# The large activations of a two-block transformer move by 64 bytes in SBUF

## The chip, the cores and the metric

The kernel runs on one core of a Trainium2 chip. The metric is the device time of one execution in microseconds (us), the median of several runs. The engines are TensorE (PE, with its weight loads shown apart as PEld), VectorE (DVE), ScalarE (ACT), GpSimd (POOL) and SyncE (SP), which here issues the large DMAs.

## The reference, cut to what matters

Two blocks of two layers each act on one sequence of 256 tokens by 1024 channels, all in float32. What takes the time are plain products of the activations with large weights:

```python
# block 1, layer l
proj = x @ w_in                      # 1024 x 2560; then attention and an mLSTM
g_a, g_m = jnp.split(jax.nn.sigmoid(x @ w_gate + b_gate), 2, axis=-1)
merged = g_a * (y_a @ w_br_a) + g_m * (y_m @ w_br_m)
y = merged @ w_o
x = layer_norm(ALPHA * x + y, ...)
y = swiglu(x, ffn_w13, ffn_w2)       # layer 0, hidden width 2816
y = moe_ffn(x, ...)                  # layer 1: 8 experts of width 3584, 2 per token
# block 2, layer l
p = rms_norm(x, g) @ w_in            # then a conformer convolution, block attention, gated linear attention
x = x + jnp.concatenate([y_a, y_b, y_c], axis=-1) @ w_out
u = causal_depthwise_conv(rms_norm(x, g) @ ffn_w_up, ffn_conv_w, ffn_conv_b)
x = x + (jax.nn.silu(u[..., :D_FF]) * u[..., D_FF:]) @ ffn_w_down
```

## The kernel before

Each weight unit is 1 MB (128 partitions by 2048 floats). SP loads units into `raw`, a ring of six. ScalarE rounds a unit into `w_hi` (type float32r, line 1452) and VectorE writes the rest, raw minus w_hi, into `w_lo` (line 1885); both are rings of three. Activations are split in the same way: `xT_hi`/`xT_lo` (x transposed, 8 chunks of 128 channels by 256 tokens), `yA`, `yM` (outputs of the mixers' branches), `hT` (hidden of block 1's layers), `h2` (hidden of block 2's), `xg` (tokens gathered for an expert). `product` (lines 705 to 709) makes three matmuls of it: hi·hi on L707, hi·lo on L708, lo·hi on L709. In the profile's names the operand that streams comes first, then the one that is loaded as weights: `ps<-xT_hi,w_hi` streams xT against loaded weights, `ps<-w_hi,xT_hi` the other way round.

Two helpers call it most. `project_T` gives the result transposed: it loads 128 x 128 pieces of the weights and streams 256 tokens of xT, 16 products, so 48 matmuls, per unit. `project_tok` loads pieces of xT and streams 256 columns of weights, 48 matmuls per unit too. Feed-forward steps are two `project_T` units and one down product, in which hT (or h2) is loaded and 512 columns of weights stream (24 matmuls). The experts load xg and hT and stream 512 columns. Block 2's `w_out` loads yA or yM and streams 512 columns. In mixer 1 (one per layer of block 1) stand 14 `project_T` units, 8 `project_tok` units (four of them the out projection w_o) and 4 branch units that stream yA or yM; in mixer 2 (block 2) 6 and 5, and 4 of `w_out`. There the depthwise convolution runs beside them, partly on POOL. `busy_while_norm` keeps PE running through a norm with products of yA_hi with itself that nobody reads (L776).

The order of each engine's instructions is written out by hand. What this change is about is where tiles lie. `sb` allocates them one behind the other in each partition and pads a tile whose size isn't a multiple of 64 bytes; scopes that have ended give their space to the next. In the built program `raw` starts at byte 16512 of a partition, which is 128 modulo 256; `raw`, `w_hi` and `w_lo` are multiples of 256 long, so all three lie at 128. `x_gap` (16 floats) then puts x, xT_hi, xT_lo, yA, yM and the statistics behind them at 192. `hT_gap` (48 floats) puts hT and xg at 128, and h2 comes to lie at 128 without a gap of its own.

Of the kernel before, what the change touches and what calls it, by code (L numbers as in the profile page):

```python
# [30 lines left out]
P = 128  # L31
# [181 lines left out]
def build(nc, A, out):  # L213

    ctx = ExitStack()
    with ctx:
        def sb(name, shape, dt=F32, scope=None, pad=True):

            t = (scope or ctx).enter_context(nc.sbuf_tensor(name, shape, dt))
            size = int(np.prod(shape[1:])) * (2 if dt == BF16 else 4)  # L220
            short = -size % LINE // ROUND * ROUND
            if pad and short:
                (scope or ctx).enter_context(nc.sbuf_tensor(name + "_pad", [P, short // 4], F32))
            return t
# [7 lines left out]
        raw = sb("raw", [P, RAW, UW])  # L232
        w_hi = sb("w_hi", [P, SPL, UW], F32R)
        w_lo = sb("w_lo", [P, SPL, UW], F32R)
        sb("x_gap", [P, 16])
        x = sb("x", [P, TT, D])
        xT_hi = sb("xT_hi", [P, KC, S], F32R)
        xT_lo = sb("xT_lo", [P, KC, S], F32R)
# [22 lines left out]
        def const_tile(name, group, scope=None):  # L261
            t = sb(name, [P, sum(group.values())], scope=scope)
            at = 0
            for n, w in group.items():
                K[n] = t[:, at:at + w]
                at += w
            return t
# [4 lines left out]
        with ExitStack() as b1:  # L272
# [53 lines left out]
            with ExitStack() as s:  # L326
                sa = sb("sa", [P, 2, HALF], scope=s)
                hf = sb("hf", [P, 2, HALF], scope=s)
                sb("hT_gap", [P, 48], scope=s)
                hT_hi = sb("hT_hi", [P, 2, 2, S], F32R, scope=s)  # L330
                hT_lo = sb("hT_lo", [P, 2, 2, S], F32R, scope=s)
                xg_hi = sb("xg_hi", [P, KC, P], F32R, scope=s)
                xg_lo = sb("xg_lo", [P, KC, P], F32R, scope=s)

                slot_of = sb("slot_of", [P, TT, 2 * E_N + 1], scope=s, pad=False)
                gate_of = sb("gate_of", [P, TT, 2 * E_N + 1], scope=s, pad=False)
                pick = sb("pick", [P, TT, P], scope=s)
                put = sb("put", [P, TT, P], scope=s)
                eo = sb("eo", [P, D], scope=s)
                er = sb("er", [P, D], scope=s)  # L340
                y_sum = sb("y_sum", [P, TT, D], scope=s)
                xr = sb("xr", [P, D], scope=s)
                token_of = sb("token_of", [P, 1], I32, scope=s, pad=False)
                share = sb("share", [P, 2, TT], scope=s, pad=False)
                which = sb("which", [P, 2, TT], I32, scope=s, pad=False)
                lg8 = sb("lg8", [E_N, S], scope=s)
                lg = sb("lg", [P, TT, E_N], scope=s)
                cmp2 = sb("cmp2", [P, 2, TT, E_N * E_N], scope=s)
                rt = sb("rt", [P, 6, TT, E_N], scope=s)
                valid, vals, same = [cmp2[:, 0, :, 2 * E_N * i:2 * E_N * (i + 1)] for i in range(3)]  # L350
        with ExitStack() as b2:
            cst2 = const_tile("cst2", CONST2, b2)
            cols2 = sb("cols2", [P, 252], scope=b2)
            with ExitStack() as s:
                rows2 = sb("rows2", [P, 3, P], scope=s)
            egT = sb("egT", [P, 2, S], scope=b2)
            with ExitStack() as s:
                xn = sb("xn", [P, TT, D], scope=s)
            st8 = sb("st8", [P, NCH, 2, GDV], scope=b2)
            with ExitStack() as m2:  # L360
                avT = sb("avT", [P, 2, CW - 1 + S], scope=m2)
                agT = sb("agT", [P, 2, S], scope=m2)
                cvT = sb("cvT", [P, 2, S], scope=m2)
                qcT = sb("qcT", [P, 2, S], scope=m2)
                kcT = sb("kcT", [P, 2, S], scope=m2)
                vc = sb("vc", [P, TT, GH * GDV], scope=m2)
                rt2 = sb("rt2", [P, TT, GH * GDV], scope=m2)
                w16 = sb("w16", [P, KC, 16], scope=m2)
                laT = sb("laT", [P, 2, S], scope=m2)
                cumT = sb("cumT", [P, 2, S], scope=m2)  # L370
                dec = sb("dec", [P, 2, NCH], scope=m2)
                atT = sb("atT", [P, GH, TT, P], scope=m2)
                qbT = sb("qbT", [P, 2, S], scope=m2)
                kbT = sb("kbT", [P, 2, S], scope=m2)
                with ExitStack() as s:
                    gT = sb("gT", [16, S], scope=s)
                    wg = sb("wg", [16, 2 * P], scope=s)
                vb = sb("vb", [P, TT, HB * HDB], scope=m2)
                with ExitStack() as s:
                    kdz = sb("kdz", [P, TT * 2, 2, P], scope=s)  # L380
                    w16_hi = sb("w16_hi", [P, KC, 16], F32R, scope=s)
                    w16_lo = sb("w16_lo", [P, KC, 16], F32R, scope=s)
                sb0 = sb("sb0", [P, HB, P], scope=m2)
                sb1 = sb("sb1", [P, HB, S], scope=m2)
                with ExitStack() as s:
                    qgm = sb("qgm", [P, 2, TT, 4, P], scope=s)
                pT2 = sb("pT2", [P, 2, 3, P], scope=m2)
                oc = sb("oc", [P, TT, GH * GDV], scope=m2)
            with ExitStack() as s:
                u_a = sb("u_a", [P, 2, 2, 2 + S], scope=s)  # L390
                u_g = sb("u_g", [P, 2, 2, 2 + S], scope=s)
                c_a = sb("c_a", [P, 2, 2, S], scope=s)
                c_g = sb("c_g", [P, 2, S], scope=s)
                h2f = sb("h2f", [P, 2, HALF], scope=s)
                h2_hi = sb("h2_hi", [P, 2, 2, S], F32R, scope=s)
                h2_lo = sb("h2_lo", [P, 2, 2, S], F32R, scope=s)

# [2326 lines left out]
```

How the kernel before makes its waits and increments, by code:

```python
        @block.sync  # L421
# [1 line left out]
            def load(u, src, width):  # L423
                slot = u.const % RAW
                sp.wait_ge(S_.lo_ready, u.value(plus=1))
                dst = raw[:, slot, 0:width].rearrange("p (k n) -> p k n", k=src.shape[1])
                sp.dma_start(dst, src).then_inc(raw_landed[slot], 16)
# [53 lines left out]
            def store_out(item, rows_of):  # L482
                sp.wait_ge(S_.eo_ready, item.value(plus=2))
                sp.dma_start(rows_of, eo[:]).then_inc(S_.eo_stored, 16)
# [40 lines left out]
                    load(u + (22 + n), columns(A["w_o"][L], c0, 256)[:, k0:k0 + depth, :], depth * 256)  # L526
                if L == 0:
                    feed_forward(Count(MIX1_UNITS), A["ffn_w13"][0], A["ffn_w2"][0], DENSE_STEPS)
                else:
                    for n in range(4):
                        load(Count(MOE_UNIT0 + n), expert_up(0, 0, n // 2, n % 2), UW)
                    for j in range(1, EARLY):
                        expert_step(Count(0), 0, 0, j)
                    expert_pass(0)
            sp.wait_ge(S_.extra_ready, 1)
            extra = sp.value_load(extra_sb[0:1, 0:1], min_val=0, max_val=1)
            with sp.If(extra == 1):
                expert_step(Count(E_N), 0, E_N - 1, 0)
# [17 lines left out]
            for h in range(2):
                sp.wait_ge(S_.result_ready, h + 1)
                sp.dma_start(out[0].rearrange("(t p) d -> p t d", p=P)[:, :, h * HALF:(h + 1) * HALF],
# [894 lines left out]
            def used(u):  # L1455
                act.wait_ge(S_.unit_used, u.value(plus=SPL + 1))
```

## Time and profile before

| | us |
|---|---|
| median of 3 runs | 2210.59 (2210.38 to 2212.41) |
| the profiled execution | 2208.81 |
| its span | 2207.0 |
| PE busy in it | 2163.2 (98%) |
| DVE busy | 1729.4 (78%) |
| ACT busy | 1333.5 (60%) |
| POOL busy | 265.1 (12%) |

The span runs from the first to the last instruction. Matmuls are pipelined, so their busy times overlap: what one costs is the time from its start to the next one's start. Times in the timeline are given to a hundredth of a us, so an interval is taken over a stretch of many matmuls.

### The profile page before, as it was taken

Reading aid. Unit: us, or ns where it says so; the run is one execution under the profiler, and the core shown is the slowest. Engines: PE = TensorE matmul, PEld = TensorE weight load, DVE = VectorE, ACT = ScalarE, POOL = GpSimd, SP = SyncE. Lnnn points to the kernel's source line nnn. Section 1 sums busy time; section 2 is a strip of 40 time slices with the busy share of each in tenths; the row PEclk is TensorE's granted clock in tenths of the full one; section 3 lists DMA queues with packets and bytes.
Section 4 is the critical chain, followed back from the end, with each engine's and each line's share of the span. In section 5 each row is a group of like instructions: output and inputs, shape, how many; then the busy total and the mean of one; then the engine's idle time right before and its main releaser. Section 6 shows DMA issues by size and latency. Waiting matters only on the chain.

```text
span 2207.0 us, 35000 instructions
## 1 busy us (share of the span) xinstructions
PE 2163.2 (98%) x13541; PEld 1921.2 (87%) x13541; DVE 1729.4 (78%) x1734; ACT 1333.5 (60%) x1226; POOL 265.1 (12%) x207
## 2 busy tenths in 40 slices
PE   8999999999999999999999999999998999999998
PEld 8899999999988888888888888787897999888997
DVE  5557545656788888888888888989788877798776
ACT  5644434464477777777777777776556444646444
POOL 2000000100000000000000000115293000590000
PEclk9999999999999999999999999999999999999999
DMA  9445655744599999999999999999733555434551
GB/s 300 148 136 176 208 187 190 246 125 152 191 330 368 380 373 386 384 371 389 375 381 374 383 376 381 357 380 365 237 127 122 191 178 202 138 128 158 183 200 47
DMA packets 309656, 569.57 MB, mean 258 GB/s; under 512 B 10323, under 2 KB 146245, under 8 KB 309489
## 3 DMA queue, kind: packets, MB, share of 16 engines
q1 hardware_dynamic: 303792, 548.53, 70.2%
q0 software_dynamic: 5776, 19.85, 2.8%
q8 instruction: 58, 0.95, 0.2%
q14 instruction: 30, 0.24, 0.0%
HBM read 562.56 MB, written 10.50 MB: 260 GB/s over the span
## 4 chain that ended last, share of the span: by engine, by line
PE 84%; POOL 5%; DVE 4%; ACT 2%; POOLq 2%; issue 2%; DVEq 1%; DMA 1%; ACTq 0%; SPq 0%
PE ps L707 26%; PE ps L709 26%; PE ps L708 26%; POOL agT L689 3%; POOLq L688 2%; DVE w_lo L1885 2%; POOL tap L683 2%; PE ps L1149 1%; ACT w_hi L1452 1%; PE ps L923 0%; DMA xr<-rows,token_of 0%; PE ps L758 0%; PE ps L915 0%; PE ps L1132 0%; PE ps L769 0%
## 5 line engine op out<-in xcount | busy, mean ns | idle before, releaser
L1885 DVE TENSOR_TENSOR w_lo<-raw,w_hi 128x2048 fp32r<-128x2048 f32 x518 | 1196.1, 2317 | 281.3 <-ACT w_hi L1452 278.5
L1452 ACT ACTIVATE w_hi<-raw 128x2048 fp32r<-128x2048 f32 x518 | 986.5, 1909 | 307.2 <-PE ps L709 298.9
L707 PE MATMUL ps<-xT_hi,w_hi 128*128 128x256 f32 (+1 forms) x1712 | 483.7, 283 | 6.5 <-DVE xT_lo L1916 3.5
L708 PE MATMUL ps<-xT_lo,w_hi 128*128 128x256 f32 (+1 forms) x1712 | 477.9, 279 | 0.0
L709 PE MATMUL ps<-xT_hi,w_lo 128*128 128x256 f32 (+1 forms) x1712 | 477.9, 279 | 0.0
L707 PE MATMUL ps<-w_hi,xg_hi 128*128 128x512 f32 x896 | 356.3, 398 | 4.3 <-DVE w_lo L1885 4.3
L709 PE MATMUL ps<-w_hi,xg_lo 128*128 128x512 f32 x896 | 349.9, 391 | 0.0
L708 PE MATMUL ps<-w_lo,xg_hi 128*128 128x512 f32 x896 | 349.0, 390 | 0.0
L707 PEld LDWEIGHTS ps<-xT_hi,w_hi 128*128 128x128 f32 (+1 forms) x1712 | 319.9, 187 | 11.9 <-issue 5.9
L708 PEld LDWEIGHTS ps<-xT_lo,w_hi 128*128 128x128 f32 (+1 forms) x1712 | 319.4, 187 | 1.4
L709 PEld LDWEIGHTS ps<-xT_hi,w_lo 128*128 128x128 f32 (+1 forms) x1712 | 320.2, 187 | 0.3
L707 PE MATMUL ps<-w_hi,hT_hi 128*128 128x512 f32 x536 | 209.9, 392 | 1.3 <-DVE hT_lo L2371 0.8
L709 PE MATMUL ps<-w_hi,hT_lo 128*128 128x512 f32 x536 | 208.8, 390 | 0.0
L708 PE MATMUL ps<-w_lo,hT_hi 128*128 128x512 f32 x536 | 208.6, 389 | 0.0
L707 PEld LDWEIGHTS ps<-w_hi,xg_hi 128*128 128x128 f32 x896 | 168.4, 188 | 40.1 <-DVE w_lo L1885 6.8
L709 PEld LDWEIGHTS ps<-w_hi,xg_lo 128*128 128x128 f32 x896 | 168.1, 188 | 36.5
L708 PEld LDWEIGHTS ps<-w_lo,xg_hi 128*128 128x128 f32 x896 | 168.6, 188 | 33.0
L707 PEld LDWEIGHTS ps<-w_hi,hT_hi 128*128 128x128 f32 x536 | 100.6, 188 | 22.5 <-DVE w_lo L1885 2.1
L709 PEld LDWEIGHTS ps<-w_hi,hT_lo 128*128 128x128 f32 x536 | 100.7, 188 | 21.2
L707 PE MATMUL ps<-w_hi,xT_hi 128*128 128x256 f32 x416 | 118.9, 286 | 0.0
L708 PEld LDWEIGHTS ps<-w_lo,hT_hi 128*128 128x128 f32 x536 | 100.7, 188 | 20.4
L708 PE MATMUL ps<-w_lo,xT_hi 128*128 128x256 f32 x416 | 117.4, 282 | 0.0
(488 smaller groups left out, 2640.3 us busy)
## 6 DMA issues: line engine op xcount, KB each, us to landing
raw<-in_exp_w SPq DMA_DIRECT2D x336, 1024.0 KB, 7.1
raw<-in_ffn_w_up SPq DMA_DIRECT2D x44, 1024.0 KB, 5.0
raw<-in_w_in SPq DMA_DIRECT2D x41, 1024.0 KB, 6.0
raw<-in_ffn_w SPq DMA_DIRECT2D x33, 1024.0 KB, 5.0
raw<-in_ffn_w_down SPq DMA_DIRECT2D x22, 1024.0 KB, 5.4
raw<-in_w_gate SPq DMA_DIRECT2D x16, 1024.0 KB, 8.1
raw<-in_w_out SPq DMA_DIRECT2D x8, 1024.0 KB, 4.8
raw<-in_w_o SPq DMA_DIRECT2D x6, 1024.0 KB, 5.7
```

The source lines that it names most:

```text
L683: pool.tensor_scalar(dst[:, c, :], avT[:, c, k:k + S], cols2[:, 2 * k + c:2 * k + c + 1], None, ALU.mult)
L688: pool.drain()
L689: m = pool.tensor_tensor(conv_part[:], conv_part[:], tap2[:, k % 2], ALU.add)
L707: pe.matmul(out, lhs[0], rhs[0], start=first, stop=False)
L708: pe.matmul(out, lhs[0], rhs[1], start=False, stop=False)
L709: return pe.matmul(out, lhs[1], rhs[0], start=False, stop=last)
L1149: m = pe.transpose(ps[:, 7, c * P:(c + 1) * P], hf[:, 0, c * P:(c + 1) * P], ident)
L1452: act.activation(w_hi[:, u.const % SPL, 0:width], raw[:, u.const % RAW, 0:width], ACT.Copy)\
L1885: dve.tensor_tensor(w_lo[:, u.const % SPL, 0:width], raw[:, u.const % RAW, 0:width], w_hi[:, u.const % SPL, 0:width].bitcast(F32), ALU.sub ...
```

## The change

Three gaps change. `x_gap` doubles, to 32 floats, so everything that is allocated behind w_lo starts 64 bytes later: x, xT, yA, yM lie at remainder 0 modulo 256, norm_gb, cst, xn and others at 64 in place of 0. `hT_gap` shrinks by the same 64 bytes, so hT, xg and all behind them in that scope (pick, eo, y_sum, xr) keep their addresses. A new `h2_gap` of 48 floats puts h2 256 bytes higher, at 128 as before. No instruction changes on any engine, nor its place in the order.

```diff
         w_lo = sb("w_lo", [P, SPL, UW], F32R)
-        sb("x_gap", [P, 16])
+        sb("x_gap", [P, 32])
         x = sb("x", [P, TT, D])
...
                 hf = sb("hf", [P, 2, HALF], scope=s)
-                sb("hT_gap", [P, 48], scope=s)
+                sb("hT_gap", [P, 32], scope=s)
                 hT_hi = sb("hT_hi", [P, 2, 2, S], F32R, scope=s)
...
                 h2f = sb("h2f", [P, 2, HALF], scope=s)
+                sb("h2_gap", [P, 48], scope=s)
                 h2_hi = sb("h2_hi", [P, 2, 2, S], F32R, scope=s)
```

Start modulo 256 of the operands of large products (from the built programs):

| tile | before | after |
|---|---|---|
| w_hi, w_lo | 128 | 128 |
| xT_hi, xT_lo | 192 | 0 |
| yA, yM (hi, lo) | 192 | 0 |
| hT, xg, h2 (hi, lo) | 128 | 128 |
| w16_hi, w16_lo (weights of the rank-16 gate) | 64 | 128 |

## Rows read from the trace of the kernel before

**Rows 1.** The page: busy time by engine, and shares of the last chain.
```profile
PE 2163.2 (98%) x13541; PEld 1921.2 (87%) x13541; DVE 1729.4 (78%) x1734; ACT 1333.5 (60%) x1226; POOL 265.1 (12%) x207
...
PE 84%; POOL 5%; DVE 4%; ACT 2%; POOLq 2%; issue 2%; DVEq 1%; DMA 1%; ACTq 0%; SPq 0%
```

**Rows 2.** The page's costliest groups: count | busy us, mean ns | idle before.
```profile
L707 PE MATMUL ps<-xT_hi,w_hi 128*128 128x256 f32 (+1 forms) x1712 | 483.7, 283 | 6.5 <-DVE xT_lo L1916 3.5
...
L707 PE MATMUL ps<-w_hi,xT_hi 128*128 128x256 f32 x416 | 118.9, 286 | 0.0
```

**Rows 3.** Groups of instructions by line and form: columns as in rows 2.
```profile
L707 PE MATMUL ps<-yA_hi,w_hi 128*128 128x256 f32 x64 | 17.9, 279 | 0.0
...
L2013 DVE TENSOR_TENSOR x<-x,ps 128x512 f32<-128x512 f32 x16 | 10.7, 685 | 7.3 <-PE ps L709 7.3
...
L2371 DVE TENSOR_TENSOR hT_lo<-ps,hT_hi 128x512 fp32r<-128x512 f32 x56 | 38.3, 684 | 0.0
```

**Rows 4.** Timeline of PE, feed-forward, block 2: start us, us, instruction, merged count.
```profile
1730.26 0.28 PE L707 MATMUL ps<-xT_hi,w_hi 128*128 128x256 f32 x1
...
1741.57 0.40 PE L707 MATMUL ps<-w_hi,h_hi 128*128 128x512 f32 x1
...
1747.05 0.28 PE L707 MATMUL ps<-xT_hi,w_hi 128*128 128x256 f32 x1
```

**Rows 5.** Timeline of PE, two T units of mixer 1, layer 0.
```profile
122.04 0.28 PE L708 MATMUL ps<-xT_lo,w_hi 128*128 128x256 f32 x1
...
127.37 0.38 PE L986 MATMUL ps<-vme,wt 128*128 128x129 f32 x2
...
148.01 0.28 PE L708 MATMUL ps<-xT_lo,w_hi 128*128 128x256 f32 x1
...
153.54 0.28 PE L707 MATMUL ps<-yA_hi,w_hi 128*128 128x256 f32 x1
```

**Rows 6.** Timeline of PE, tok units and busy_while_norm of mixer 1, layer 0.
```profile
80.61 0.28 PE L708 MATMUL ps<-w_lo,xT_hi 128*128 128x256 f32 x1
...
91.26 0.28 PE L709 MATMUL ps<-w_hi,xT_lo 128*128 128x256 f32 x1
...
176.15 0.28 PE L707 MATMUL ps<-w_hi,xT_hi 128*128 128x256 f32 x1
...
198.77 3.99 PE L776 MATMUL ps<-yA_hi 128*128 128x256 f32 x32
```

**Rows 7.** Timeline of PE, an expert's down product, and w_out with yA.
```profile
642.75 0.39 PE L707 MATMUL ps<-w_hi,hT_hi 128*128 128x512 f32 x1
...
648.19 0.39 PE L707 MATMUL ps<-w_hi,xg_hi 128*128 128x512 f32 x1
...
1684.72 0.39 PE L707 MATMUL ps<-w_hi,yA_hi 128*128 128x512 f32 x1
...
1695.92 0.39 PE L776 MATMUL ps<-yA_hi 128*128 128x256 f32 x2
```

**Rows 8.** Timeline of PE, block 2, layer 0: rank-16 gate, then a T unit.
```profile
1593.09 0.28 PE L708 MATMUL ps<-xT_lo,w_hi 128*16 128x256 f32 x1
...
1595.69 0.28 PE L707 MATMUL ps<-xT_hi,w_hi 128*128 128x256 f32 x1
...
1601.02 0.28 PE L709 MATMUL ps<-xT_hi,w_lo 128*128 128x256 f32 x1
```

**Rows 9.** Stretches: us, busy by engine (count), PE clock, DMA share, GB/s.
```profile
1582.00:1673.00 91.00, 85.08 (x770) 80.51 (x769) 75.92 (x118) 48.06 (x58) 81.94 (x63) 1.00 0.40 130
1700.00:1888.00 188.00, 186.79 (x1328) 174.98 (x1329) 148.74 (x199) 90.56 (x93) 0.00 (x0) 1.00 0.53 181
...
14.00:206.00 192.00, 189.92 (x1553) 182.98 (x1554) 117.88 (x157) 100.11 (x133) 12.07 (x15) 1.00 0.61 185
```

## The prediction

> **What bounds the kernel now.** I read the page's busy times and its chain first. TensorE is busy 98% of the span, and the chain that ended last is 84% PE, 5% POOL and 4% DVE [rows 1]. So the time is mostly the sum of the intervals from one matmul's start to the next one's, and what an address can change is that interval. The mean duration in the groups of instructions does not show it, as matmuls are pipelined (283 ns each, [rows 2]); it is read from the timeline, as the time between the starts of two rows divided by the matmuls between them, which are counted from the code.
>
> Every large matmul is one of a product's three: hi·hi, hi·lo, lo·hi, each with a weight load of 128 columns. Four forms occur, by what streams ("moving") and what is loaded ("stationary"); remainders are modulo 256:
>
> - T: xT (192) streams 256 columns, weights (128) are loaded. 1712 per line, 5136 in all [rows 2]. In the feed-forward of block 2, 96 of them go from 1730.26 to 1741.57 us [rows 4]: 11.31 us, **117.8 ns** each. In mixer 1 one unit of the same form takes 127.37 − 122.04 = 5.33 us for 47, **113.4 ns**, and a later one 153.54 − 148.01 = 5.53 us, 117.7 ns [rows 5]. Same tiles, same shape, two paces.
> - tok: weights (128) stream 256 columns, xT (192) is loaded; 1248 [rows 2]. 94 intervals in 91.26 − 80.61 = 10.65 us, 113.3 ns; but 192 in 198.77 − 176.15 = 22.62 us, 117.8 ns [rows 6].
> - 512 columns: weights stream, hT, h2 or xg (128) is loaded: 24 in 648.19 − 642.75 = 5.44 us, **226.7 ns**. With yA (192) loaded: 48 in 1695.92 − 1684.72 = 11.20 us, **233.3 ns** [rows 7].
> - busy_while_norm: yA against yA, both at 192: 32 in 3.99 us, the last one alone being 0.28 [rows 6, 2]: 3.71/31 = **119.7 ns**.
>
> Three things follow. The granted clock is 1.00 here [rows 9], the level of 2.4 GHz, at which one column a cycle would be 106.7 ns for 256; the best pace here is 113.3 and 226.7, one part in sixteen more in both widths. Above that there is a second loss, 4.4 ns (256) or 6.7 ns (512), that is there or not. And it goes with the remainders of both operands but also with how a stretch began: in block 2 the rank-16 gate, whose loads are only 16 columns, starts a stretch at 113 ns (23 intervals in 2.60 us), and the T unit behind it, of full width, stays there: 47 intervals in 1601.02 − 1595.69 = 5.33 us [rows 8]. I read that as two streams, loads and moving columns, that get in each other's way at some phases and distances and not at others; the trace shows the paces, not the cause.
>
> **The change, part by part.** No instruction is added, removed or moved on any engine; the diff only shifts addresses. xT, yA, yM, x and nearly all else after w_lo go up by 64 bytes, and hT, xg, h2 keep remainder 128.
>
> *The 512-column products with hT, h2, xg* keep both remainders: zero. The experts are thus untouched.
>
> *T and tok* have remainders 0 and 128 in place of 192 and 128: the distance goes from 64 to 128, the farthest possible. No row shows full-width loads at this distance. The nearest, by remainders, is the rank-16 gate (xT at 192 against w16 at 64, also 128 apart), at 113 ns; the nearest by width are the two paces above, and the equal remainders at 119.7. So the bounds are 113.3 (gain 4.4 ns) and 119.7 (loss 1.9), and a far one of 117.8 + 6.7 = 124.5, if the loss that yA showed among the 512s came on top. I take 113.3: at distance 0 the 256-column form runs at 119.7, at 64 it is 113.3 or 117.8, so the farther the better, and the only row at 128 is at the best pace.
>
> The sum, with 4.45 ns for every matmul that now runs at 117.8:
> - feed-forward, 3 layers x 22 T units x 48 = 3168: 14.1 us. They are bound by PE: in block 2's first one PE is busy 186.8 of 188 us, DVE 148.7, DMA 0.53 [rows 9]; a step 4% shorter leaves DVE at 82%, so no other engine becomes the bound.
> - mixer 1, two layers x (14 T units less the one at 113) x 48 = 1248: 5.6 us. PE is busy 189.9 of 192 us from 14 to 206 us [rows 9].
> - out projections of mixer 1, 4 tok units x 48 x 2 = 384, and yA/yM streaming against weights, 64 x 3 x 2 = 384 [rows 3]: 3.4 us.
> - mixer 2, T units 0 and 1 of both layers, 192: 0.9 us. The rest of mixer 2 stands ahead of the convolution on POOL, which is busy 81.9 of 91 us there [rows 9] and sets the end: nothing gained there, and nothing lost either as long as PE (85.1 of 91) keeps under it.
> - 512 columns against yA and yM in mixer 2, 192 matmuls, half of them ahead of the convolution's end: ±6.7 ns x 96 = ±0.6 us. No row shows it; I take zero.
>
> Together 24.0 us. Against the profiled execution (2208.81 us, 2207.0 of it span) that is 2184.8; the median of the runs is 1.8 us above it, so the forecast is **2186** (2186.6 rounded down).
>
> *The other engines.* VectorE adds into x at 192 in 685 ns per 512 columns and subtracts to hT_lo at 128 in 684 [rows 3]: another remainder costs them nothing measurable; taken as zero.
>
> The Trainium skill speaks against any effect: TensorE: Matmul & The Clock Gate, in "Step-by-step: what each phase is for", says that TensorE has two independent SBUF read ports, one for the moving operand and one for weight loads, so that loading the next weights takes no read bandwidth from the running matmul. By that rule the sum would be zero and the time 2210.6. The trace disagrees: 226.7 against 233.3 ns [rows 7] for the same shape, with only the loaded tile changed. The same page, in "Back-to-back issue gap", gives N/2.4 + 2.5 ns, 109 ns for 256 columns; by that the sum would be an estimated 8.6 ns in place of 4.45 per matmul; no product in rows 4 to 8 is under 113.
>
> **The rivals.**
>
> 1. *The pace doesn't depend on this distance* (no change): what picks between 113 and 118 is how a stretch begins. For it: both paces occur with the same addresses [rows 5, 6], and T behind a down product is always at 117.8 [rows 4]. Against it: 226.7 and 233.3. Time 2210.6, ±4 with the few stretches that happen to switch.
>
> 2. *The new distance collides always* (slower): place, every T and tok stretch; price, the 119.7 of the equal remainders. That is +1.9 ns for the 5376 matmuls counted above, 10.2 us, and 6.4 ns for what of mixer 1 is now at 113.3 (one T and three tok units per layer by the same reading of the timeline, 384 matmuls), 2.5 us: 2223. With 124.5 it would be 2249. It decides from the point where T exceeds 118.6 ns (0.8 ns x 5376 = 4.4 us, 0.2%).
>
> 3. *Partly* (faster): a stretch takes the good pace only where it begins well, say half of them: 2198.
>
> 4. *The gap doesn't move what it says:* then all is as before. The sizes (x_gap 64 to 128 bytes, hT_gap 192 to 128, a new h2_gap of 192) leave hT where it was and put h2 256 higher, so I give it no chance of its own.
>
> **How the numbers follow.** Full gain 0.38, part of it 0.14, no change 0.20, slower 0.28 (two thirds of it near 2223, a third above). The trend over distances 0 and 64 and the one row at 128 speak for the gain; that no full-width row at 128 exists is why it isn't more. The range 2180 to 2224 takes in the full gain (with a little more from the tok stretches and yA), the partial one, no change and about two thirds of the slower case, some 0.85; it leaves out the far bound. Faster by over 0.2% (4.4 us, about what a measurement of this kernel can tell from no change) 0.52, within 0.20, slower 0.28. Of the likeliest case alone the range is 2180 to 2194.
>
> **What would show it.** In the changed kernel: T behind a down product in a feed-forward at 113.3 ns, so 96 in 10.88 us and a step of two T units and a down product at 16.3 us in place of 16.79 [rows 4]; the out projections of mixer 1 at 113.3; the experts' products unchanged at 226.7; mixer 2 up to the convolution's end as long as now. Wrong it would be if T stays at 117.8 (rival 1), goes to 119.7 or above (rival 2), or if PE gains and another engine's wait shows up at the feed-forward's steps. An unchanged time with T at 113.3 would mean that the feed-forward is not bound by PE after all.

## The result, and the profile after

The changed kernel takes 2220.08 us (median of 8 runs, 2218.47 to 2222.09) against 2211.11 (8 runs, 2209.26 to 2213.23): a ratio of 1.004, 95% interval [1.003, 1.005]. It is slower by 0.4%, where 2186 was forecast. The profiled execution took 2222.09 us, 2220.3 of it span; before it was 2208.81 and 2207.0, so the two traces are 13.3 us apart and the medians 9.0. The profiled execution before is faster than all of its eight runs and the one after is the slowest of its eight, so the stages below, which add up to 13.3, show some 4 us more than two typical runs would.

The page of the changed kernel (its lines behind the first gap are one higher: a product's matmuls are L708 to L710 here), the rows that answer to [rows 1, 2]:

```profile
PE 2177.9 (98%) x13541; PEld 1936.5 (87%) x13541; DVE 1729.7 (78%) x1734; ACT 1333.7 (60%) x1226; POOL 267.8 (12%) x207
...
PE 81%; POOL 5%; DVE 5%; ACT 2%; POOLq 2%; issue 2%; DMA 2%; DVEq 1%; ACTq 0%
...
L708 PE MATMUL ps<-xT_hi,w_hi 128*128 128x256 f32 (+1 forms) x1712 | 487.8, 285 | 5.7 <-DVE xT_lo L1917 3.5
```

PE still sets the end, with the same number of matmuls and 14.7 us more of busy time; DVE's sum is the same to 0.3 us. The mean of a T matmul goes only from 283 to 285 ns, so the reading has to come from starts. The timeline of PE at the places of [rows 4 to 8], in order of time:

```profile
82.49 0.28 PE L709 MATMUL ps<-w_lo,xT_hi 128*128 128x256 f32 x1
...
93.63 0.28 PE L710 MATMUL ps<-w_hi,xT_lo 128*128 128x256 f32 x1
...
123.88 0.28 PE L709 MATMUL ps<-xT_lo,w_hi 128*128 128x256 f32 x1
...
129.46 0.50 PE L987 MATMUL ps<-vme,wt 128*128 128x129 f32 x3
...
150.41 0.28 PE L709 MATMUL ps<-xT_lo,w_hi 128*128 128x256 f32 x1
...
155.99 0.28 PE L708 MATMUL ps<-yA_hi,w_hi 128*128 128x256 f32 x1
...
178.78 0.28 PE L708 MATMUL ps<-w_hi,xT_hi 128*128 128x256 f32 x1
...
201.56 2.68 PE L777 MATMUL ps<-yA_hi 128*128 128x256 f32 x21
...
651.24 0.39 PE L708 MATMUL ps<-w_hi,hT_hi 128*128 128x512 f32 x1
...
656.68 0.39 PE L708 MATMUL ps<-w_hi,xg_hi 128*128 128x512 f32 x1
...
1602.13 0.28 PE L709 MATMUL ps<-xT_lo,w_hi 128*16 128x256 f32 x1
...
1604.83 0.28 PE L708 MATMUL ps<-xT_hi,w_hi 128*128 128x256 f32 x1
...
1610.41 0.28 PE L710 MATMUL ps<-xT_hi,w_lo 128*128 128x256 f32 x1
...
1693.89 0.40 PE L708 MATMUL ps<-w_hi,yA_hi 128*128 128x512 f32 x1
...
1705.09 1.10 PE L777 MATMUL ps<-yA_hi 128*128 128x256 f32 x8
...
1739.55 0.28 PE L708 MATMUL ps<-xT_hi,w_hi 128*128 128x256 f32 x1
...
1751.06 0.39 PE L708 MATMUL ps<-w_hi,h_hi 128*128 128x512 f32 x1
...
1756.55 0.28 PE L708 MATMUL ps<-xT_hi,w_hi 128*128 128x256 f32 x1
```

Read as starts, form by form:

- T behind a down product: 96 in 1751.06 − 1739.55 = 11.51 us, **119.9 ns** each (117.8 before, [rows 4]); the step takes 17.00 us in place of 16.79.
- The two T units of mixer 1, 113.4 and 117.7 ns before [rows 5]: 47 in 5.58 us both times, **118.7**. The good pace is gone and the bad one is worse.
- tok: 94 in 11.14 us, 118.5 (113.3 before, [rows 6]), and the out projection 192 in 22.78 us, 118.6 (117.8 before).
- 512 columns: the expert's 24 in 5.44 us, 226.7 as in [rows 7]; w_out with yA 48 in 11.20 us, 233.3 as in [rows 7].
- The rank-16 gate of layer 0: 23 in 2.70 us, 117.4 (113 before, [rows 8]); T behind it 47 in 5.58 us, 118.7 (113.4 before).

The windows that answer to [rows 9], the first moved by 11 us and the second by 9, as some 9 us had been lost by then: us, busy by engine (count), PE clock, DMA share, GB/s.

```profile
1593.00:1684.00 91.00, 85.74 (x761) 80.94 (x760) 75.59 (x123) 45.95 (x56) 79.99 (x59) 1.00 0.42 136
1709.00:1897.00 188.00, 186.63 (x1318) 175.08 (x1318) 147.27 (x197) 88.75 (x86) 0.00 (x0) 1.00 0.52 179
14.00:206.00 192.00, 191.01 (x1533) 184.23 (x1533) 115.85 (x153) 98.21 (x127) 12.01 (x15) 1.00 0.61 185
```

The granted clock is 1.00 in all three, as before, so it is no slower clock. Nor does the work of another engine explain it: in the 96 T matmuls from 1739.55 us on, the intervals from start to start repeat 117, 120, 123 ns, in threes like the matmuls of a product, from the third product to the last, while VectorE is idle for 2 of the 11.51 us and ScalarE for nearly 5. In 188 us of feed-forward PE starts 1318 matmuls in place of 1328, in 192 us of mixer 1 1533 in place of 1553.

Where the 13.3 us between the two traces lie, each stretch taken from the start of its first matmul in one timeline and in the other:

| stretch | before | after | more |
|---|---|---|---|
| mixer 1, layer 0 (to 206.19 / 208.99) | 206.19 | 208.99 | 2.80 |
| feed-forward, layer 0 | 193.70 | 195.77 | 2.07 |
| mixer 1, layer 1, to the experts | 203.02 | 206.67 | 3.65 |
| experts, to block 2 | 978.24 | 978.61 | 0.37 |
| mixer 2, layer 0 | 119.57 | 119.85 | 0.28 |
| feed-forward | 191.80 | 193.83 | 2.03 |
| mixer 2, layer 1 | 119.42 | 119.42 | 0.00 |
| feed-forward, to the end | 195.06 | 197.16 | 2.10 |

### The profile page after: what moved, and what is told of

The parts are those of the page before. It is cut to its first block, busy times and chain, and to the rows that moved or that the text cites. A ratio compares the mean times of both kernels' runs of the same rounds, so it can differ in the third digit from the quotient of the medians.

```text
span 2220.3 us, 35000 instructions
## 1 busy us (share of the span) xinstructions
PE 2177.9 (98%) x13541; PEld 1936.5 (87%) x13541; DVE 1729.7 (78%) x1734; ACT 1333.7 (60%) x1226; POOL 267.8 (12%) x207
## 4 chain that ended last, share of the span: by engine, by line
PE 81%; POOL 5%; DVE 5%; ACT 2%; POOLq 2%; issue 2%; DMA 2%; DVEq 1%; ACTq 0%
PE ps L708 25%; PE ps L710 25%; PE ps L709 25%; POOL agT L690 3%; DVE w_lo L1886 2%; POOLq L689 2%; DMA xr<-rows,token_of 2%; POOL tap L684 2%; ACT w_hi L1453 1%; PE ps L1150 1%; PE ps L924 0%; PE ps L759 0%; PE ps L1133 0%; PE ps L916 0%; PE ps L770 0%
## 5 line engine op out<-in xcount | busy, mean ns | idle before, releaser
L708 PE MATMUL ps<-xT_hi,w_hi 128*128 128x256 f32 (+1 forms) x1712 | 487.8, 285 | 5.7 <-DVE xT_lo L1917 3.5
L710 PE MATMUL ps<-xT_hi,w_lo 128*128 128x256 f32 (+1 forms) x1712 | 486.2, 284 | 0.0
L709 PE MATMUL ps<-xT_lo,w_hi 128*128 128x256 f32 (+1 forms) x1712 | 485.6, 284 | 0.0
L708 PE MATMUL ps<-w_hi,xg_hi 128*128 128x512 f32 x896 | 355.6, 397 | 4.4 <-DVE w_lo L1886 4.3
L710 PE MATMUL ps<-w_hi,xg_lo 128*128 128x512 f32 x896 | 349.4, 390 | 0.0
L708 PEld LDWEIGHTS ps<-xT_hi,w_hi 128*128 128x128 f32 (+1 forms) x1712 | 323.6, 189 | 11.0 <-issue 5.9
L710 PEld LDWEIGHTS ps<-xT_hi,w_lo 128*128 128x128 f32 (+1 forms) x1712 | 322.8, 189 | 0.3
L708 PE MATMUL ps<-w_hi,hT_hi 128*128 128x512 f32 x536 | 209.6, 391 | 1.3 <-DVE hT_lo L2372 0.8
L710 PE MATMUL ps<-w_hi,hT_lo 128*128 128x512 f32 x536 | 208.8, 390 | 0.0
L708 PEld LDWEIGHTS ps<-w_hi,xg_hi 128*128 128x128 f32 x896 | 168.3, 188 | 39.7 <-DVE w_lo L1886 6.9
L710 PEld LDWEIGHTS ps<-w_hi,xg_lo 128*128 128x128 f32 x896 | 168.2, 188 | 36.0
L708 PEld LDWEIGHTS ps<-w_hi,hT_hi 128*128 128x128 f32 x536 | 100.7, 188 | 22.7 <-DVE w_lo L1886 2.2
L708 PE MATMUL ps<-w_hi,xT_hi 128*128 128x256 f32 x416 | 119.4, 287 | 0.0
L710 PEld LDWEIGHTS ps<-w_hi,hT_lo 128*128 128x128 f32 x536 | 100.6, 188 | 21.1
L709 PE MATMUL ps<-w_lo,xT_hi 128*128 128x256 f32 x416 | 117.8, 283 | 0.0
```

What stands on the lines that cost most here:

```text
L708: pe.matmul(out, lhs[0], rhs[0], start=first, stop=False)
L709: pe.matmul(out, lhs[0], rhs[1], start=False, stop=False)
L710: return pe.matmul(out, lhs[1], rhs[0], start=False, stop=last)
```

## The experiments

All times of one kernel come from one chip, beside runs of the kernel before, which took 2210.9 to 2211.6 us in the four sets; each ratio is to the runs beside it. In the tables "pace" is the mean of the intervals from one start to the next within stretches of one form, the first and last of a stretch left out, and those over 135 ns (260 for 512 columns), which are waits. Two theories were tried. **Distance** (called pair where only a matmul's own two operands are meant): the remainder of one operand against the other's sets the pace. **Start:** of the paces that a pair of remainders has, a stretch takes one by how the stretch ahead of it ends.

### Other distances

x at 64, which is 64 below the weights' 128 where the kernel before is 64 above:

```diff
-        sb("x_gap", [P, 16])
+        sb("x_gap", [P, 48])
...
-                sb("hT_gap", [P, 48], scope=s)
+                sb("hT_gap", [P, 16], scope=s)
...
+                sb("h2_gap", [P, 32], scope=s)
```

> x, xT, yA, yM at remainder 64, weights, hT, xg, h2 at 128 as before: the distance is 64 as before, on the other side (streamed minus loaded is -64 for T, +64 before). Theory of the distance, if only its size counts: T behind a down product at 117.8 ns, a feed-forward step 16.79 us, about 2211 us. If the side counts: T away from 117.8. Theory of the own place (x at 0 is bad, x at 192 is good whatever the weights do): says nothing sure of 64; 2211 to 2222.

Measured: 2200.39 us (2198.96 to 2203.77), 0.9953 [0.994, 0.9967]. It is faster than both kernels. x at 128, distance 0:

```diff
-        sb("x_gap", [P, 16])
...
-                sb("hT_gap", [P, 48], scope=s)
+                sb("hT_gap", [P, 64], scope=s)
...
+                sb("h2_gap", [P, 16], scope=s)
```

> x, xT, yA, yM at remainder 128 like the weights, hT, xg, h2: distance 0 everywhere. Theory of the distance: T at 119.7 to 120, the pace that busy_while_norm had at distance 0, so 2221 to 2225 us; the 512-column products with yA and yM at 226.7 in place of 233.3. Theory of the own place: near 2211, as nothing lies at 0. A monotonic trend of distance (0 slow, 64 between, 128 fast) is already ruled out by the changed kernel.

Measured: 2220.09 us, 1.004 [1.0027, 1.0054], the same loss as the change. In block 2, layer 0 of this run, the rank-16 gate, the T unit behind it, and the last matmul of that unit:

```profile
1600.42 0.28 PE L708 MATMUL ps<-xT_lo,w_hi 128*16 128x256 f32 x1
...
1603.03 0.28 PE L707 MATMUL ps<-xT_hi,w_hi 128*128 128x256 f32 x1
...
1608.67 0.28 PE L709 MATMUL ps<-xT_hi,w_lo 128*128 128x256 f32 x1
```

The gate takes 113.5 ns (23 in 2.61 us) where T takes 120.0 (47 in 5.64 us): narrow loads don't show what full-width loads from the same region cost. Then everything 64 higher together, weights included, so that each distance is that of before and each place another:

```diff
+        sb("raw_gap", [P, 16])
         raw = sb("raw", [P, RAW, UW])
...
-                share = sb("share", [P, 2, TT], scope=s, pad=False)
-                which = sb("which", [P, 2, TT], I32, scope=s, pad=False)
+                share = stat[:, 248:248 + 2 * TT].rearrange("p (a t) -> p a t", a=2)
+                which = stat[:, 252:252 + 2 * TT].bitcast(I32).rearrange("p (a t) -> p a t", a=2)
```

> The kernel before with a gap of 64 bytes ahead of raw: raw and the weights at 192, x, xT, yA, yM at 0, hT, xg, h2 at 192: x lies where the changed kernel has it, but every distance is as before (share and which move into unused columns of stat to make room). Theory of the distance: T at 117.8, 2211 us. Theory of the own place (0 modulo 256 is bad for x): T at 118.7 to 120, 2220 us.

Measured: 2211.91 us, 1.0006 [0.9997, 1.0015]; paces T 117.7, tok 115.0, yA on weights 117.8, as before. So, for this move of 64 bytes, what counts is the distance between two operands, not where either lies. (Which units of mixer 1 have 113 and which 118 did change: the T unit at 24.7 us runs at 113.3 here and at 117.8 before, the one at 121.5 us the other way round. The mean is the same.) Last, steps of 32 bytes, x at 96 and at 32:

```diff
-        sb("x_gap", [P, 16])
+        sb("x_gap", [P, 56], pad=False)
...
-                sb("hT_gap", [P, 48], scope=s)
+                sb("hT_gap", [P, 8], scope=s, pad=False)
...
+                sb("h2_gap", [P, 24], scope=s, pad=False)
```

> x, xT, yA and yM at 96, 32 bytes below the weights' 128; hT, xg and h2 stay at 128. Theory 'line' (what counts is the 64-byte line in which an operand starts): as at 64, T 113.3 or 117.8, 2200. Theory 'bytes' (the pace changes smoothly with the distance): between distance 0 (119.9 ns, 2220) and 64 below (116.4, 2200): T near 118.2 in the mean, 2210.

Measured: 2214.02 us, 1.0013 [1.0004, 1.0022].

```diff
-        sb("x_gap", [P, 16])
+        sb("x_gap", [P, 40], pad=False)
...
-                sb("hT_gap", [P, 48], scope=s)
+                sb("hT_gap", [P, 24], scope=s, pad=False)
...
+                sb("h2_gap", [P, 40], scope=s, pad=False)
```

> x, xT, yA and yM at 32, 96 bytes below the weights. Line: as at 0, T 118.7 or 120, 2220. Bytes: between 64 below (116.4, 2200) and 128 (119.5, 2220): T near 118 in the mean, 2210.

Measured: 2215.10 us, 1.0018 [1.0009, 1.0027]. Theory line falls: 96 is not as 64 and 32 not as 0. T's mean came out where bytes put it (118.3 and 118.4), the time 4 to 5 us above its 2210. That 2210 was too low for its own T: 118.2 is more than the 117.6 that goes with 2211 in the kernel before. It also left out tok, which at x 32 is at 119.9. Put together (paces in ns):

| x at | distance | us | T, all | T behind down | tok | yA on weights | 512, yA loaded |
|---|---|---|---|---|---|---|---|
| 128 | 0 | 2220.1 | 119.9 | 120.0 | 119.9 | 120.0 | 226.7 |
| 96 | −32 | 2214.0 | 118.3 | 118.3 | 116.9 | 118.3 | 233.3 |
| 64 | −64 | 2200.4 | 116.4 | 117.8 | 114.9 | 113.3 | 228.9 |
| 32 | −96 | 2215.1 | 118.4 | 118.7 | 119.9 | 118.0 | 233.4 |
| 0 (the change) | 128 | 2220.1 | 119.5 | 120.0 | 118.7 | 118.7 | 232.8 |
| 192 (before) | 64 | 2211.1 | 117.6 | 117.8 | 115.5 | 117.8 | 233.4 |

The farthest distance is as bad as none and 64 is best. Both sides of it have the same two paces for T, 113.3 to 113.9 and 117.8, but with x at 64 about a third of the T matmuls run at the good one and with x at 192 about one in 26, so the sides differ in how often the good pace is taken. The timeline of PE with x at 64, where yA and yM stream against weights and in a step of the feed-forward:

```profile
152.22 0.28 PE L708 MATMUL ps<-yA_hi,w_hi 128*128 128x256 f32 x1
...
163.10 0.28 PE L708 MATMUL ps<-yM_hi,w_hi 128*128 128x256 f32 x1
...
1742.56 0.28 PE L708 MATMUL ps<-xT_hi,w_hi 128*128 128x256 f32 x1
...
1753.86 0.39 PE L708 MATMUL ps<-w_hi,h_hi 128*128 128x512 f32 x1
...
1759.30 0.28 PE L708 MATMUL ps<-xT_hi,w_hi 128*128 128x256 f32 x1
```

96 of the first kind in 10.88 us, 113.3 ns, and yet T behind a down product takes 11.30 us for 96, 117.7, as before [rows 4]. The pair is the same in kind (streaming activations at 64, loading weights at 128), and so distance alone doesn't set it.

### How a stretch begins

First an attempt from outside: in the kernel before, three products that load 16 columns, as the rank-16 gate's do ([rows 8]), but of yA, which lies at 192 like the xT that streams, ahead of each T step of a feed-forward but the first; from the third step on they stand between the down product and T.

```diff
                     pe.wait_ge(sig["h_ready"], dyn.value(plus=1))
+                    if xT is None:
+                        for _ in range(3):
+                            pe.matmul(ps[0:16, 4 + 2 * odd, 0:S], yA_hi[:, 0, 0:16], xT_hi[:, 0, :], start=True, stop=True)
```

> The kernel before, with three products ahead of the first T unit of each feed-forward step that load 16 columns only and stream xT (256 columns) into the bank that T then overwrites: work that the result doesn't need. Theory of the start (how a stretch begins picks between 113.3 and 117.8 at the same addresses): the T units behind them run at 113.3, a step costs 3 x 0.113 more and 96 x 4.45 ns less, about 0.09 us less, 30 steps: about 2208 us. If the pace doesn't depend on the start: T at 117.8, 30 x 0.34 = 10 us more, 2221 us.

Measured: 2221.01 us, 1.0047 [1.0033, 1.006]. Timeline of PE, the second and third steps of block 2's first feed-forward, and the start of the fourth:

```profile
1721.13 0.52 PE L790 MATMUL ps<-xT_hi,yA_hi 128*16 128x256 f32 x3
...
1721.49 0.28 PE L707 MATMUL ps<-xT_hi,w_hi 128*128 128x256 f32 x1
...
1732.37 0.39 PE L707 MATMUL ps<-w_hi,h_hi 128*128 128x512 f32 x1
...
1738.18 0.28 PE L707 MATMUL ps<-xT_hi,w_hi 128*128 128x256 f32 x1
...
1749.49 0.40 PE L707 MATMUL ps<-w_hi,h_hi 128*128 128x512 f32 x1
...
1754.96 0.51 PE L790 MATMUL ps<-xT_hi,yA_hi 128*16 128x256 f32 x3
...
1755.32 0.28 PE L707 MATMUL ps<-xT_hi,w_hi 128*128 128x256 f32 x1
```

The second step runs at 113.3 ns (96 in 10.88 us from 1721.49), the third and those behind it again at 117.8 (11.31 us from 1738.18), as do the steps of the other two feed-forwards. A step is 17.14 us, 0.35 over before, which for 30 steps is the loss of 10 us, as expected for no effect. So the two paces are there at x 192 too, but these narrow loads have the good one behind them in one step of 30, and never behind a down product. Next, what really stands ahead of T: the down product. From the version with x at 64, only h2 is moved, so block 2's down products end otherwise, and the T units are the same instructions at the same addresses.

```diff
-                sb("h2_gap", [P, 32], scope=s)
+                sb("h2_gap", [P, 16], scope=s)
```

> Built on the version with x, xT, yA and yM at 64 (2200.4 us): h2 goes from 128 to 64 as well, so block 2's down products load from 64 and the T units behind them stay as they are. hT and block 1 don't move. Theory 'pair' (a matmul's pace comes from its own two operands): T behind a down product in block 2 stays at 117.8 ns; the down products go from 226.7 to the 229 that yA and yM showed at 64, +2.4 ns x 528 = +1.3 us: 2201.7. Theory 'start' (which of a pair's two paces a stretch takes is set by how the stretch ahead ends): T behind them leaves 117.8 in block 2, at best for 113.3: 2000 matmuls x 4.45 ns = -8.9 us + 1.3: 2193. Block 1's feed-forward (hT at 128) stays at 117.8 in both.

Measured: 2202.73 us, 0.9967 [0.9955, 0.9979]: T stays at 117.8, the down products go to 229.6. As the theory pair had it.

```diff
-                sb("h2_gap", [P, 32], scope=s)
```

> The same with h2 at 0, so that block 2's down products run at distance 128. Pair: T stays at 117.8; the down products go to the 232 to 233 that yA and yM showed at that distance, +6 ns x 528 = +3.2 us: 2203.6. Start: T behind them leaves 117.8, at best -8.9 + 3.2 us: 2194.7; if start is right in general, but this end of the stretch isn't the one that helps, T stays here and moves in the run with h2 at 64 (or the other way round).

Measured: 2197.50 us, 0.9941 [0.9927, 0.9955]. Timeline of PE, two steps of block 2 with h2 at 0:

```profile
1725.02 0.28 PE L707 MATMUL ps<-xT_hi,w_hi 128*128 128x256 f32 x1
...
1730.36 0.28 PE L709 MATMUL ps<-xT_hi,w_lo 128*128 128x256 f32 x1
...
1730.73 0.28 PE L708 MATMUL ps<-xT_lo,w_hi 128*128 128x256 f32 x1
...
1736.26 0.39 PE L707 MATMUL ps<-w_hi,h_hi 128*128 128x512 f32 x1
...
1741.83 0.28 PE L707 MATMUL ps<-xT_hi,w_hi 128*128 128x256 f32 x1
...
1752.72 0.39 PE L707 MATMUL ps<-w_hi,h_hi 128*128 128x512 f32 x1
...
1758.30 0.28 PE L707 MATMUL ps<-xT_hi,w_hi 128*128 128x256 f32 x1
```

In the second of them T takes 10.89 us for 96, **113.4 ns**, and so it does in the steps behind it, while block 1's feed-forward, with hT left at 128, stays at 117.8 in the same run. The first of them shows the pick at work: its first unit runs at 113.6 ns (47 in 5.34 us from 1725.02), then PE waits, and the second unit, the same form at the same addresses, runs at 117.7 (47 in 5.53 us from 1730.73). The down product itself costs more, 24 in 5.58 us, 232.5 ns in place of 226.7; the step is 16.47 us against 16.74. This is the same pair of T at two paces by what stands ahead, so the start is shown, here at distance −64. Theory pair falls.

The time alone would not show it, as the interval of this ratio overlaps that of the version with h2 at 128 (0.9953 [0.994, 0.9967]); the paces do. With x at 64 and h2 at 128 all 27 T stretches right behind a down product run at 117.8 ns; with h2 at 0 the 18 of block 2 start at 113.4 to 113.6 and the 9 of block 1 stay at 117.8. Not every pick follows from addresses, though. Ahead of the first down product of block 2, where nothing has used h2 yet, a T stretch of its first feed-forward (74 matmuls) runs at 117.8 ns with x at 64 and h2 at 128, and at 113.3 to 113.6 with h2 at 64 or 0: the same instructions at the same addresses. What else decides there, no run shows.

Is it all of the down product or its last loads? Here h2_hi stays at 128 and only h2_lo, which a product loads last, is at 0:

```diff
                 sb("h2_gap", [P, 32], scope=s)
                 h2_hi = sb("h2_hi", [P, 2, 2, S], F32R, scope=s)
+                sb("h2_mid", [P, 32], scope=s)
                 h2_lo = sb("h2_lo", [P, 2, 2, S], F32R, scope=s)
```

> x, xT, yA and yM at 64; h2_hi stays at 128, h2_lo alone goes to 0. Each product loads hi, hi, lo, so the last load ahead of T is from 0 and two thirds of the loads are from 128. If the last loads ahead of T decide its pace: T at 113.4 in block 2 (-8.4 us), the down products about a third of the way from 226.9 to 232.3, +1.8 ns x 528 = +1 us: 2200.4 - 7.4 = 2193. If the whole stretch does: T stays at 117.8, 2201.4.

Measured: 2203.53 us, 0.9965 [0.9953, 0.9977]: T at 117.8, the down products at 231.2. The last load alone doesn't bring it. The same in the kernel before, x at 192:

```diff
+                sb("h2_gap", [P, 32], scope=s)
                 h2_hi = sb("h2_hi", [P, 2, 2, S], F32R, scope=s)
```

> The kernel before, with a gap of 32 floats ahead of h2, so that h2 goes from 128 to 0 and nothing else moves; x, xT, yA and yM stay at 192. Theory 'start': what the run with x at 64 and h2 at 0 showed (T behind a down product at 113.4 ns in block 2) comes from the down product's end, and 192 is 64 away from the weights as 64 is, so T behind it goes from 117.8 to 113.4 here too: -4.4 ns x 1920 = -8.4 us, the down products at 232.3 in place of 227.7: +4.6 ns x 528 = +2.4 us: 2205. Theory 'side': only 64 below the weights can take the good pace behind a down product: T stays at 117.8, 2213.5.

Measured: 2214.77 us, 1.0014 [1.0005, 1.0023]. T stays: 96 from 1751.87 to 1763.17 us, 117.7 ns, and only the down product gets dearer, 5.60 us:

```profile
1751.87 0.28 PE L708 MATMUL ps<-xT_hi,w_hi 128*128 128x256 f32 x1
...
1763.17 0.40 PE L708 MATMUL ps<-w_hi,h_hi 128*128 128x512 f32 x1
...
1768.77 0.28 PE L708 MATMUL ps<-xT_hi,w_hi 128*128 128x256 f32 x1
```

So I expected too much of it in this place: 64 above the weights isn't reached by this end of the stretch, 64 below is. And in the changed kernel, x at 0:

```diff
-                sb("h2_gap", [P, 48], scope=s)
+                sb("h2_gap", [P, 16], scope=s)
```

> The changed kernel with h2 at 0 in place of 128, so that block 2's down products too run at distance 128. Start (the end of the down product sets which of the pair's paces T takes, at every distance): T behind them leaves 119.97 for the other pace of this distance, 118.65: -1.3 ns x 1920 = -2.5 us, the down products from 228.3 to 232.3: +2.1 us: 2220 as after, but T at 118.65. Side (only at 64 below the weights does the end of the down product matter): T stays at 119.97: 2222. In both, T stays above the 117.8 of before: at 128 no start gives less than 118.65.

Measured: 2218.76 us, 1.0037 [1.0023, 1.0051]. Timeline of PE, one step of block 2:

```profile
1754.39 0.28 PE L708 MATMUL ps<-xT_hi,w_hi 128*128 128x256 f32 x1
...
1765.78 0.39 PE L708 MATMUL ps<-w_hi,h_hi 128*128 128x512 f32 x1
...
1771.35 0.28 PE L708 MATMUL ps<-xT_hi,w_hi 128*128 128x256 f32 x1
```

96 in 11.39 us, 118.6 ns, where the changed kernel has 119.9 behind its down product. The start picks at this distance as well, between 118.6 and 120.0; both are worse than the worse pace of before, 117.8.

### The version that beats both

x, xT, yA and yM at 64, h2 at 0, and block 1's layer 0 gets hidden tiles of its own at 0 (they lie over those of the experts, which keep 128, as their products are the larger part and run best there):

```diff
+            with ExitStack() as s:
+                sb("sa_place", [P, 2, HALF], scope=s)
+                sb("hf_place", [P, 2, HALF], scope=s)
+                sb("hD_gap", [P, 48], scope=s)
+                hD_hi = sb("hD_hi", [P, 2, 2, S], F32R, scope=s)
+                hD_lo = sb("hD_lo", [P, 2, 2, S], F32R, scope=s)
...
-                    feed_forward(Count(MIX1_UNITS), DENSE_STEPS, Count(0), hT_hi, hT_lo, F1, L * 12 + 8)
+                    feed_forward(Count(MIX1_UNITS), DENSE_STEPS, Count(0), hD_hi, hD_lo, F1, L * 12 + 8)
```

> The version with x at 64 and h2 at 0 (2197.5 us), and the hidden of block 1's layer 0 in tiles of its own at 0 (hT and xg of the experts stay at 128). Start: T behind a down product goes to 113.4 in that feed-forward too: -4.4 ns x 960 = -4.2 us, its 264 down matmuls from 226.8 to 232.3: +1.4 us: 2194.7. Otherwise T stays at 117.8 there: 2198.9.

Measured: 2194.68 us (2193.74 to 2197.59), 0.9931 [0.9918, 0.9944]. Timeline of PE, a step in block 1 and one in block 2, and the page's busy time:

```profile
233.53 0.28 PE L713 MATMUL ps<-xT_hi,w_hi 128*128 128x256 f32 x1
...
244.42 0.39 PE L713 MATMUL ps<-w_hi,hD_hi 128*128 128x512 f32 x1
...
250.00 0.28 PE L713 MATMUL ps<-xT_hi,w_hi 128*128 128x256 f32 x1
...
1737.56 0.28 PE L713 MATMUL ps<-xT_hi,w_hi 128*128 128x256 f32 x1
...
1748.45 0.39 PE L713 MATMUL ps<-w_hi,h_hi 128*128 128x512 f32 x1
...
1754.03 0.28 PE L713 MATMUL ps<-xT_hi,w_hi 128*128 128x256 f32 x1
```

```profile
PE 2148.5 (98%) x13541; PEld 1905.1 (87%) x13541; DVE 1728.2 (79%) x1734; ACT 1334.0 (61%) x1226; POOL 265.4 (12%) x207
```

Both steps take 16.47 us, T 113.4 ns (10.89 us for 96) and the down product 5.58 us. The expectation of 2194.7 was worked out from the run with h2 at 0 and holds; 3 us between two versions is no more than runs of one kernel differ by, so what shows the gain is the pace, 113.4 or 113.5 ns in all 27 T stretches behind a down product. PE's busy time is 14.7 us under that of before [rows 1] at the same count, and PE is still 98% busy.

## Why the prediction was wrong, point by point

**What bounds the kernel: held.** A feed-forward step lost 0.21 us, and 96 T matmuls that go from 117.8 to 119.9 ns lose 96 x 2.1 = 0.20; in the other direction the last version's T saved 0.42 us a step and its down product gave back 0.10. What a T matmul gains or loses reaches the end one for one.

**The paces and their reading from starts: held** for what is there before. At distances of whole 64 bytes the runs show few paces: 113.3 and 117.8 on either side of the weights, 118.6 and 120.0 at 128, 120.0 at 0.

**The step that failed** is in the part on T and tok: "I take 113.3: at distance 0 the 256-column form runs at 119.7, at 64 it is 113.3 or 117.8, so the farther the better". The trend was drawn from two distances, and the one row taken for 128 was none. The runs show no trend: T at 119.9 (0), 118.3 (−32), 116.4 (−64), 118.4 (−96), 119.5 (128), 117.6 (64). The rank-16 gate, which carried the argument, doesn't load from one remainder. Its weights lie in `w16_hi = sb("w16_hi", [P, KC, 16], ...)` and are loaded as `v[:, k, :]`, chunk by chunk; a chunk of 16 floats is 64 bytes, so its eight loads start at 64, 128, 192, 0 and so on, and only a quarter of them are 128 from xT. It runs at 113 ns in the kernel before and at 113.5 with x at 128, where T takes 120.0; it was slower, at 117, only with x at 0 or 32, and there in one of the two layers. Full-width T at 128 is nowhere under 118. So the 24.0 us of gain, 4.45 ns for each of 5376 matmuls, became a loss.

**Rival 2 is what happened**, the new distance always worse, and its price was near: 119.7 ns was taken from the equal remainders, T has 119.5 and tok 118.7. That the pace of distance 0 fits distance 128 is luck: the prediction borrowed it without a reason why the two should agree. Its sum of 10.2 + 2.5 = 12.7 us stands beside 13.3 between the traces, 6.2 of it in the three feed-forwards (1.9 x 3168 = 6.0 by the rival); in the medians, 2223 beside 2220.1. It had 0.28, since I took the single narrow row for more than it was.

**Rival 1 was half of the truth.** "What picks between 113 and 118 is how a stretch begins" is shown by the run with h2 at 0: T at the same addresses at 117.8 or 113.4. As the whole story it falls, as the start only picks among the paces of a distance.

**Rivals 3 and 4 fall:** no T stretch of 20 or more matmuls in the changed kernel is under 118.3 ns, and the paces moved with the gaps.

**512 columns with hT, h2, xg: zero held** for the experts (226.7, and the stretch 0.37 us longer in 978); the down products of the feed-forward went from 227.7 to 228.3 in the mean, 0.4 us that the text did not have. **512 with yA and yM: held**, 233.4 to 232.8 and 232.3, inside the ±0.6 us. **Mixer 2: held**, 0.28 and 0.00 us longer, though T is slower there: the convolution on POOL sets the end. **Other engines: held**, DVE 1729.4 and 1729.7 us.

**The range** of 2180 to 2224 held the time only because it reached to rival 2; the sign of the forecast was wrong. Three smaller slips had no part in that: the down product that loads h2 takes 5.48 us for 24 in [rows 4], 228.3 ns and not the experts' 226.7; the 5136 T matmuls take in 48 of the rank-16 gate; and by its own prices the far case comes to 2251, not 2249.

TensorE: Matmul & The Clock Gate of the Trainium skill, in "Step-by-step: what each phase is for", has two independent SBUF read ports for moving operand and weight load. By that, where the loaded tile lies should cost nothing. The prediction set it aside on 226.7 against 233.3 ns, and the runs bear that out: with x at 64, moving h2 alone from 128 to 0 takes the down product from 226.7 to 232.5 ns, and the same instructions at the same clock take 2194.7 to 2220.1 us by where their operands lie. Why the pace depends on the pair, no run here shows.

**Left open:** why the good pace is taken so much more often 64 below the weights than 64 above, by what the end of a stretch picks, whether 256 is the period (no run moved a streamed operand by 256 alone), and the distances 32 and 96 above the weights, which were not tried.

## What to carry to other kernels

In a kernel that is bound by PE, with weight loads that overlap products, the remainder of one operand against the other can be a tuning knob. Here it was worth 0.7% over the kernel before and 1.2% from the worst layout to the best, and it costs a gap: sweep it in small steps with a run for each, don't extend a trend from two points or from a row of another shape, and work out from the code where such a row's operands start. Read it in starts per matmul of each form, stretch by stretch, since a pair can have two paces at the same addresses; then look at what runs just ahead, because a product that is made 0.1 us slower can buy 0.4 us in the one behind it. Keep what the gap mustn't move (here the experts' 512-column loads) at its own distance.

## What was not expected of the hardware

- The loss by distance isn't monotonic or symmetric: T, in the mean, is at 119.9, 118.3, 116.4, 118.4, 119.5 and 117.6 ns at 0, −32, −64, −96, 128 and 64. For 512 columns with loads of yA it is another order, with 0 the best: 226.7, 233.3, 228.9, 233.4, 232.8, 233.4.
- It isn't only a matter of the 64-byte line in which an operand starts: 32 bytes either way from the best place cost 13.6 and 14.7 us.
- A stretch mostly keeps the pace with which it starts until another form or a wait comes: 96 matmuls over two units at 113.4 ns, but 113.6 ahead of one short wait (some 0.14 us) and 117.7 behind it, with x at 64 and h2 at 0.
- The product ahead can set the pace of the one behind: h2 at 0 gives T 113.4 ns with x at 64, h2_lo alone at 0 gives 117.8, and h2 at 0 does nothing for T with x at 192.
